# GpSimd splits k and q of a differential attention without waiting for VectorE's mix, and k ahead of q

### What does this kernel compute?

```python
def diff_attention(q, k, v, lam, slopes):
    """q, k: (B,S,H,2,Dh) normalised; v: (B,S,H,2Dh). Returns (B,S,H,2Dh)."""
    ...
    def block(args):
        qblk, qp = args
        s = jnp.einsum('bqhce,bkhce->bchqk', qblk, k).astype(jnp.float32) * scale
        dist = jnp.abs(qp[:, None] - pos[None, :]).astype(jnp.float32)
        s = s - slopes[:, None, None] * dist
        a = jax.nn.softmax(s, axis=-1)
        w = a[:, 0] - lam * a[:, 1]
        return jnp.einsum('bhqk,bkhe->bqhe', w.astype(v.dtype), v)

    out = lax.map(block, (qb, qpos))
```

### Which lines change?

Three waits on `mixed` are taken out of GpSimd's program: one in `split_q`, one ahead of each of the two instructions of `split_k`. In the loop the split of the next head's k is put ahead of the split of q. The waits for the data (`q_loaded`, `k_loaded`) and for the free buffers (`scored`) stay.

```diff
@@ -1802,7 +1802,6 @@
                 pool.wait_ge(q_loaded[n % 2], 32 * (n // 2 + 1))
                 if n >= 2:
                     pool.wait_ge(scored, 16 * (n - 1))
-                    pool.wait_ge(mixed, 4 * n - 3)
                 pool.tensor_copy(q_hi[:, n % 2], q_raw[:, n % 2]).then_inc(q_hi_made, 1)
                 pool.wait_ge(q_hi_made, n)
                 pool.tensor_tensor(q_lo[:, n % 2], q_raw[:, n % 2], q_hi[:, n % 2].bitcast(F32), ALU.subtract)\
@@ -1812,10 +1811,8 @@
                 pool.wait_ge(k_loaded, 64 * (h + 1))
                 if h >= 2:
                     pool.wait_ge(scored, 4 * NT * (h - 1))
-                pool.wait_ge(mixed, NT * (h - 1) + 6)
                 pool.tensor_copy(k_hi[:, h % 2], k_raw[:, :]).then_inc(k_hi_made, 1)
                 pool.wait_ge(k_hi_made, h)
-                pool.wait_ge(mixed, NT * (h - 1) + 7)
                 pool.tensor_tensor(k_lo[:, h % 2], k_raw[:, :], k_hi[:, h % 2].bitcast(F32), ALU.subtract)\
                     .then_inc(k_made, 1)
 
@@ -1827,9 +1824,9 @@
             split_q(1)
             bias.fill(pool, ident)
             for n in range(2, DIFF_HEADS * QUADS):
-                split_q(n)
                 if n % QUADS == 2 and n // QUADS + 1 < DIFF_HEADS:
                     split_k(n // QUADS + 1)
+                split_q(n)
```

### Where does the old version spend its time?

The page is one execution under the profiler, slowest core; times in us unless marked ns, Lnnn a source line. Parts: engine busy times, 40 slices in busy tenths (PEclk is TensorE's granted clock), DMA queues, the critical chain, the costliest instruction groups (busy, mean ns, idle before and its releaser), DMA issues. The chain is left out here.

```text
span 3042.5 us, 46602 instructions
## 1 busy us (share of the span) xinstructions
PE 2867.5 (94%) x17122; PEld 2354.7 (77%) x17122; DVE 2056.5 (68%) x3111; ACT 1538.9 (51%) x3063; POOL 1025.9 (34%) x736
## 2 busy tenths in 40 slices
PE   6899989998899999989999799899899999799998
PEld 5678868886788888879999678688777778577776
DVE  5766786666888888866666677433476776466665
ACT  6574456543777777755555322322343343354553
POOL 4667657774411110027452344300020111221111
PEclk9999999999899999999999899899999999799999
DMA  3333223333302010023332556442145456643441
GB/s 111 125 109 106 90 80 108 108 94 97 89 23 50 23 50 22 23 81 88 102 103 68 195 207 238 150 140 83 66 135 143 117 145 166 161 155 130 136 148 69
DMA packets 317405, 329.60 MB, mean 108 GB/s; under 512 B 24400, under 2 KB 259968, under 8 KB 314112
## 3 DMA queue, kind: packets, MB, share of 16 engines
q1 hardware_dynamic: 287184, 292.59, 31.6%
q0 software_dynamic: 6912, 23.07, 2.5%
q10 hardware_dynamic: 23088, 11.02, 1.6%
HBM read 217.13 MB, written 109.47 MB: 107 GB/s over the span
## 5 line engine op out<-in xcount | busy, mean ns | idle before, releaser
L1049 PE MATMUL p_acc<-p_y_hi,p_x_hi 128*128 128x512 f32 x904 | 362.3, 401 | 12.0 <-DVE p_y_lo L841 3.8
L1926 DVE CUSTOM_DVE_ANT_0 d_e<-d_score,d_dist,d_slope 128x1024 f32<-128x1024 f32 x256 | 318.5, 1282 | 60.8 <-PE d_score L1988 60.8
L1049 PE MATMUL p_acc<-p_y_lo,p_x_hi 128*128 128x512 f32 x904 | 356.0, 394 | 0.0
L1049 PE MATMUL p_acc<-p_y_hi,p_x_lo 128*128 128x512 f32 x904 | 355.9, 394 | 0.0
L562 POOL TENSOR_TENSOR p_x_lo<-k_carry,p_x_hi 128x1024 fp32r<-128x1024 f32 x113 | 279.6, 2481 | 130.4 <-ACT p_x_hi L634 130.4
L1853 ACT ACTIVATE d_e<-d_e,d_neg_top 128x2048 f32<-128x2048 f32 x128 | 257.0, 2008 | 81.3 <-DVE d_neg_top L1935 81.2
L920 DVE RECIPROCAL p_aux<-p_aux 128x512 f32<-128x512 f32 x64 | 215.1, 3361 | 57.7 <-ACT p_aux L730 57.7
L2011 PE MATMUL d_out<-d_v,d_w_t 128*128 128x128 f32 x2048 | 249.4, 275 | 0.0
L1565 PE MATMUL s_acc<-s_y_hi,s_x_hi 128*128 128x512 f32 x560 | 224.3, 401 | 23.2 <-DVE s_x_lo L1369 12.7
L2011 PEld LDWEIGHTS d_out<-d_v,d_w_t 128*128 128x128 f32 x2048 | 238.6, 192 | 0.0
L1565 PE MATMUL s_acc<-s_y_lo,s_x_hi 128*128 128x512 f32 x560 | 221.5, 396 | 0.0
(11 more groups left out here) (363 smaller groups left out, 7057.2 us busy)
## 6 DMA issues: line engine op xcount, KB each, us to landing
k_carry<-in_w_in SPq DMA_DIRECT2D x128, 256.0 KB, 3.2
k_carry<-in_a_w_in POOLq DMA_DIRECT2D x72, 256.0 KB, 3.6
cols<-p_z SPq DMA_DIRECT2D x64, 256.0 KB, 2.6
w_q<-q SPq DMA_DIRECT2D x15, 1024.0 KB, 7.7
o_parts<-l_stage SPq DMA_DIRECT2D x192, 66.0 KB, 1.7
m_o<-o_parts SPq DMA_DIRECT2D x48, 264.0 KB, 6.0
k_carry<-cols SPq DMA_DIRECT2D x48, 256.0 KB, 4.7
j_x_second<-x SPq DMA_DIRECT2D x20, 512.0 KB, 3.8
```

The costliest lines, as they stand in the source:

```text
L1049: mm = pe.matmul(bank_of(n, j), x_part[:, n % RING, j, kt], y_part[:, y_slot(n), kt], start=(kt == 0 and m == 0 and not (g == 0 and n % 2 ...
L1926: dve.tensor_tensor_reduce(e[:, m % 3, s, half * HALF:(half + 1) * HALF], score[:, 2 * half:2 * half + 2].rearrange("p a b -> p (a b)"), d ...
```

### How long did it take before?

| what | value |
|---|---|
| time before, median of 3 runs | 3044.45 us (3044.37 to 3045.24) |
| profiled execution: its own time / its span | 3044.45 us / 3042.5 us |
| PE busy in the whole span | 2867.5 us (94%) |
| DVE busy | 2056.5 us (68%) |
| ACT busy | 1538.9 us (51%) |
| POOL (GpSimd) busy | 1025.9 us (34%) |
| differential attention, 870 to 905 us (35 us): PE / DVE / ACT / POOL busy | 35.00 / 30.74 / 26.53 / 3.45 us |
| loads of 256 KB from `cols` to `k_carry`, median from issue to landing | 4.7 us |

### What was expected?

The prediction took the differential attention's ring of four engines, with TensorE waiting for VectorE's mix, as the bound. One mix delayed in each of three heads, 3 x 3.5 = 10.5 us, gave 3055 us, 8 times in 10 between 3047 and 3060.

### Did it help?

The edit cost 0.62% of the run time.

| | median | lowest to highest |
|---|---|---|
| before | 3044.84 us | 3044.37 to 3046.08 (4 runs) |
| changed | 3063.42 us | 3058.87 to 3067.48 (4 runs) |

The ratio is 1.0062 (95% interval 1.0048 to 1.0077): the change makes the kernel 18.6 us slower. Ten further runs of the changed kernel lie between 3056.68 and 3071.05 us. In the profiled executions the span goes from 3042.5 to 3062.5 us.

A forecast was written before the change was run, and what follows sets the result against it.

The forecast's parts named there:

- nobody waits for the splits: Differential attention: k of the next head is split at 824.90 and 833.70 us, long before needed; finishing sooner gains nothing.
- a delayed mix delays the end: Differential attention, four engines in one ring: VectorE's mix must end before TensorE may transpose; a tile takes about 8.8 us.
- The row that was read for this step: Differential attention: profile row read as TensorE having already stood idle 0.36 us for VectorE's mix.
- by nearly as much: Differential attention: whatever delays a mix delays the end by nearly as much; 3 x 3.5 = 10.5 us over three heads.
- 3 to 4 us: Mix due at 813.62 us: waits this long for GpSimd's k subtraction, held from about 813 to 817.6 us.
- may add a microsecond: Differential attention: the q split queued behind k may add a microsecond to the loss.
- The sum: Differential attention: one held-up mix in each of three heads, 3 x 3.5 = 10.5 us.
- the edge of the range: Whole kernel: forecast 3055 us, 8 times in 10 between 3047 and 3060 us.
- The way to the other side: Differential attention: k lands later, the mix goes first, GpSimd waits; about 3045 us, chance of the same time 0.17.
- The other splits of q: Differential attention: these follow their own loads, land between mixes and cost nothing.

### Why the prediction had the direction right and the size wrong

The main cause of the measured outcome: in each of three heads GpSimd's subtraction of the next head's k (4.6 us) began 0.01 to 0.13 us ahead of a VectorE mix, and the mix waited until it was over, in two heads until the cast of q behind it was over too. The three mixes took 6.72, 7.70 and 7.63 us instead of 2.34, 15.0 us more in sum, and TensorE, idle for 4.3 to 5.3 us each time, lost another 7.1 us at a granted clock that fell to about 0.50. With one wait put back ahead of that subtraction, and all else as changed, the kernel took 3049.96 us instead of 3063.42.

**What held.** The forecast was that nothing is gained, as nobody waits for the splits, and that k lands near 811 us, is cast by 812.9, and is subtracted from about 813 us, against a mix due at 813.62. Measured: cast from 811.71 to 813.60, subtraction at 813.68, mix at 813.69. Of the 0.6 us by which the subtraction was to be first 0.01 us was left there, and 0.08 and 0.13 us in the other two heads, so that the direction came out right with some luck. It also held that a delayed mix delays the end: the mix of the first head grew by 4.38 us, and so did the time from the mix before it. With no change to GpSimd, an extra VectorE instruction of 4.95 us ahead of each of three mixes made the kernel 18.0 us slower. The row that was read for this step does not show it: the 0.36 us of idle time were of a weight load, and the other eight transposes of a unit have the same 0.36 us with no wait that the profile shows:

```profile
881.75 0.86 PEld L1998 LDWEIGHTS d_turn<-k_ident,d_e 128*128 128x128 f32 x8 [0.36 <-issue]
```

**What failed: that a delayed mix costs the end only about its own delay, and the size of that delay.** The forecast held that a delay of the mix delays the end "by nearly as much", 3.5 us for each head, 10.5 us in all, and the time at 3055 us, most likely not over 3060. The stage grew by 22.1 us over three heads in the profiled execution, 7.4 us a head, of which only 15.0 us were the delays themselves. Three parts were missed:

1. The subtraction itself cost 4.4 us where it alone held the mix, since it began right ahead of it; "3 to 4 us" had the start 0.7 us too early, and its own rows gave 4.0 us (817.6 less 813.62), of which 3.5 went into the sum.
2. In two of three heads the cast of q behind it also went ahead of the waiting mix, for 1 us. This had been named ("may add a microsecond") but not added.
3. The granted clock had no term at all. The sum treated the delay as time that TensorE only waits. Behind 4.28 us of idle time the clock was 0.50, eight transposes took 1.97 us for 1.09, and the unit behind the held-up one took 10.6 to 11.6 us for 8.79: 2.4 us a head. That a delay and not GpSimd brings this about is shown by the delay on VectorE alone, with 0.52 for the clock behind it. That it is the clock is shown by the kernel before with only k's two waits taken out: three mixes were held up by 3.6 us each, the clock fell behind two of them and the next unit took 1.6 us longer, and behind the third it stayed at 1.00 and the next unit took 8.78 us, the ordinary time.

The first two parts are worth 15.0 us instead of 10.5; these alone give 3060 us, the edge of the range. The clock's 7.1 us carried the time beyond it. (All three give more than the 18.6 us between the medians; in the profiled execution the stages behind were 2.2 us shorter, and the runs scatter by some us.)

**The way to the other side** was that k lands later and the mix goes first. In the profiled execution it missed by 0.01 us at the first head. None of 14 runs of the changed kernel came near 3045 us (3056.68 to 3071.05). Whether the margin of some 0.1 us is behind this wide scatter, against 1.7 us over four runs of the kernel before, was not tried; each run's mixes would have to be seen.

**The other splits of q** were said to land between mixes, and in the changed kernel they do. That holds only because k goes early there: with q's wait alone taken out, the q split queues up behind k and holds up three mixes for 1.6 us each, and a fourth for 1.3 us (3052.24 against 3045.71 us). So both sets of waits on the mix's count, which no data needs, keep GpSimd out of VectorE's way.

The lock is what the Trainium skill describes (SBUF — State Buffer, SBUF: two separate sides): of a VectorE instruction with two SBUF inputs and a GpSimd instruction that reads SBUF, the one that starts first has the shared ports for a whole instruction, and the other one blocks. The trace agrees: the subtraction that came first took its ordinary 4.58 us, and the mix all of the delay.

### What carries over to other kernels?

A wait that no data needs can still be worth its place: here it puts a GpSimd instruction that reads SBUF behind a VectorE instruction with two SBUF inputs. Before taking such a wait out, lay the start of the freed instruction beside the next instruction of that kind, with what queues up behind it too. When a delay on the path leaves TensorE idle for some microseconds, price the slower clock behind it as well, from a place in the trace where it has fallen, and allow for it to stay: here idle times of 1.5 us left it at 1.00, some of 3.5 us and all of 4.3 us and more were followed by a fall.

### What did the runs show of the hardware that was not expected?

- When a GpSimd instruction ends with a VectorE instruction waiting, either may go next: at the first head of the changed kernel the mix went ahead of GpSimd's next cast (3.10 us instead of 1.04), and at the other two the cast went ahead of the mix.
- Nearly equal idle times of TensorE need not end at the same clock. With only k's waits taken out, it was idle for 3.52 us in the first head, 3.50 us in the second and 3.53 us in the third. Behind the first the eight transposes took 1.95 us; behind the second, from 977.51 us on, they took 1.10 us, and the clock fell only then (1.00 from 977 to 978 us, 0.50 from 979 to 981); behind the third they took 1.09 us and it stayed at 1.00.
